# A gated recurrence with tanh for every gate, a later first group, and ScalarE's work cut into parts

## The edit

All sigmoids of the second mixer become tanh of half the argument; the missing 0.5 and +1 go into the biases (halved once), the scale and bias of the following functions, the scale 0.25 under the root, a `scalar_tensor_tensor` with +1 where a plain multiply stood, and 0.5 at the residual. GpSimd's multiply moves to VectorE. ScalarE applies the exponentials ahead of the tanh of the variance, and the root of a head comes in the head's own turn; `highs` places the rounding of weights between these parts. The first head's gates come at step 8, not 4.

```diff
-HEAD_EVERY, HEAD_FIRST, HEAD_LATE, SIDE_LATE = 6.5, 4, 6, 3
+HEAD_EVERY, HEAD_FIRST, GATES_TAKE = 6.5, 8, 2.5
+LRU_PARTS = (0, 4, 7)
+def head_step(h):
+    return HEAD_FIRST + int(HEAD_EVERY * h)
+def unit_begins(i):
+    at = KD * (i - M2["wp"][0] - 1)
+    return at + GATES_TAKE * sum(head_step(h) < at for h in range(HEADS))
+def gates_end(h):
+    return head_step(h) + GATES_TAKE * (h + 1)
...
 # GpSimd
-                for h in range(HEADS):
-                    q = h % 2
-                    pool.wait_ge(lru_gates, h + 1)
-                    pool.tensor_tensor(out=lru_i[:, q, :, :], in0=lru_i[:, q, :, :],
-                                       in1=xa[:, h:h + 1, :].broadcast_to([P, 2, S]), op=ALU.mult)\
-                        .then_inc(lru_ix, 1)
...
 # ScalarE
-                            last = act.activation(dst, XB[2 * d + n][:, :], ACT.Sigmoid, bias=vec[:, c:c + 1])
+                            last = act.activation(dst[:, d, :], XB[2 * d + n][:, :], ACT.Tanh, scale=0.5,
+                                                  bias=vec[:, c:c + 1])
...
-                        act.activation(lru_v[:, q, d, :], ut[:, d, :], ACT.Tanh, scale=lam[:, 0, c:c + 1])
-                    if h:
-                        lru_roots(h - 1)
-                    for d in range(2):
-                        c = d * HEADS + h
-                        act.activation(lru_a[:, q, d, :], ut[:, d, :], ACT.Exp, scale=lam[:, 1, c:c + 1])\
-                            .then_inc(lru_exp, 1)
+                    for n, func, dst, ready in ((1, ACT.Exp, lru_a, lru_exp), (0, ACT.Tanh, lru_v, lru_th)):
+                        for d in range(2):
+                            c = d * HEADS + h
+                            last = act.activation(dst[:, q, d, :], ut[:, d, :], func, scale=lam[:, n, c:c + 1],
+                                                  bias=lam[:, n, c:c + 1])
+                        last.then_inc(ready, 1)
...
+                for h in range(HEADS):
+                    highs(gates_end(h) + LRU_PARTS[0])
+                    waiting_gates()
+                    lru_functions(h)
+                    highs(gates_end(h) + LRU_PARTS[1])
+                    lru_roots(h)
+                    highs(gates_end(h) + LRU_PARTS[2])
...
 # VectorE
-                    dve.wait_ge(lru_exp, 2 * (h + 1))
+                    dve.wait_ge(lru_exp, h + 1)
                     then(tt(out=squares[:, :, :], in0=lru_a[:, q, :, :], in1=lru_a[:, q, :, :], op=ALU.mult))
+                    dve.wait_ge(lru_th, h + 1)
                     stt(out=v, in0=squares[:, :, :], scalar=1.0, in1=v, op0=ALU.add, op1=ALU.mult)\
                         .then_inc(lru_var, 1)
+                    i = lru_i[:, q, :, :]
+                    then(stt(out=i, in0=i, scalar=1.0, in1=xa[:, h:h + 1, :].broadcast_to([P, 2, S]),
+                             op0=ALU.add, op1=ALU.mult))
...
                 for h in range(HEADS):
-                    side_units(HEAD_FIRST + int(HEAD_EVERY * h))
+                    side_units(gates_end(h) + LRU_PARTS[0])
                     lru_variance(h)
-                    side_units(HEAD_FIRST + int(HEAD_EVERY * (h + 1)) + SIDE_LATE)
+                    side_units(gates_end(h) + LRU_PARTS[1])
                     lru_scans(h)
```

More of the change, by code:

```diff
@@ L61 @@
 M2_KIND = {i: (name, u) for name, at in M2.items() for u, i in enumerate(at)}
-HEAD_EVERY, HEAD_FIRST, HEAD_LATE, SIDE_LATE = 6.5, 4, 6, 3
+HEAD_EVERY, HEAD_FIRST, GATES_TAKE = 6.5, 8, 2.5
+LRU_PARTS = (0, 4, 7)
+def head_step(h):
+    return HEAD_FIRST + int(HEAD_EVERY * h)
 def head_slot(h):
-    at = HEAD_FIRST + int(HEAD_EVERY * h)
+    at = head_step(h)
     return M2["wp"][0] + 1 + at // KD, at % KD
+def unit_begins(i):
[3 more added lines that the diff above has]
+    return head_step(h) + GATES_TAKE * (h + 1)
 class Tally:
@@ L121, in rolled_on @@
         t.base, t.local, t.turn = t.base + (end - start - 1) * t.per, 0, None
-def head_turn(h):
-    i, k = head_slot(h)
-    return i + 1 + (k >= HEAD_LATE)
 def columns(names_widths):
@@ L392, in build @@
         lru_exp = sem("lru_exp")
-        lru_ix = sem("lru_ix")
+        lru_th = sem("lru_th")
         lru_var = sem("lru_var")
@@ L792, in gates @@
                         c = VECS["b_gate_2"] + b + 2 * u + m
-                        last = act.activation(dst[:, 2 * u + m, :], dst[:, 2 * u + m, :], ACT.Sigmoid,
+                        last = act.activation(dst[:, 2 * u + m, :], dst[:, 2 * u + m, :], ACT.Tanh, scale=0.5,
                                               bias=vec[:, c:c + 1])
@@ L803, in lru_functions @@
                     if h:
-                        act.wait_ge(lru_exp, 2 * h)
+                        act.wait_ge(lru_th, h)
                     act.wait_ge(lru_out, h + 1)
-                    for d in range(2):
-                        for n, (name, dst) in enumerate((("ba", ut[:, d, :]), ("bx", lru_i[:, q, d, :]))):
+                    for n, (name, dst) in enumerate((("ba", ut), ("bx", lru_i[:, q, :, :]))):
+                        for d in range(2):
                             c = VECS[name + "_" + "fb"[d] + "_2"] + h
-                            last = act.activation(dst, XB[2 * d + n][:, :], ACT.Sigmoid, bias=vec[:, c:c + 1])
+                            last = act.activation(dst[:, d, :], XB[2 * d + n][:, :], ACT.Tanh, scale=0.5,
+                                                  bias=vec[:, c:c + 1])
                     last.then_inc(lru_gates, 1)
@@ L826, in lru_roots, with highs, waiting_gates @@
                     act.wait_ge(lru_var, h + 1)
[L827 to L837, removed]
+                    act.activation(lru_v[:, q, :, :], lru_v[:, q, :, :], ACT.Sqrt, scale=0.25).then_inc(lru_root, 1)
+                units, waiting = list(range(M2_UNITS)), []
+                def highs(until):
+                    while units and unit_begins(units[0] - 1) <= until:
+                        i = units.pop(0)
+                        high(nb + i, 0, A[M2_KIND[i][0] + "2"].shape[-1])
+                        if i >= 2 and M2_KIND[i - 2][0] in ("ga", "gb"):
+                            waiting.append(M2_KIND[i - 2])
+                def waiting_gates():
+                    while waiting:
+                        gates(*waiting.pop(0))
+                for h in range(HEADS):
[5 more added lines that the diff above has]
+                    highs(gates_end(h) + LRU_PARTS[2])
+                while units:
+                    highs(unit_begins(units[0]))
+                    waiting_gates()
             n_gates = Tally(gate_in)
@@ L1613, in small_lru @@
                 then(tt(out=v(4), in0=v(4), in1=v(3), op=ALU.add))
-                ts(v(0), v(4), LRU_C, None, ALU.mult)
-                then(ts(v(1), v(4), -LRU_C, None, ALU.mult))
+                ts(v(0), v(4), 0.5 * LRU_C, None, ALU.mult)
+                ts(v(1), v(4), -0.5 * LRU_C, None, ALU.mult)
+                for name, width in (("b_gate_2", 2 * KD), ("ba_f_2", 4 * HEADS)):
+                    half = vec[:, VECS[name]:VECS[name] + width]
+                    last = ts(half, half, 0.5, None, ALU.mult)
+                then(last)
             def mixer2(nb):
@@ L1718, in pool_branch @@
                     for m in range(2):
-                        last = tt(out=gate_b[:, 2 * u + m, :], in0=bank_of(i, m), in1=gate_b[:, 2 * u + m, :],
-                                  op=ALU.mult)
+                        last = stt(out=gate_b[:, 2 * u + m, :], in0=gate_b[:, 2 * u + m, :], scalar=1.0,
+                                   in1=bank_of(i, m), op0=ALU.add, op1=ALU.mult)
                     freed(i, last)
@@ L1735, in lru_scans @@
                     v = lru_v[:, q, :, :]
-                    dve.wait_ge(lru_ix, h + 1)
                     dve.wait_ge(lru_root, h + 1)
@@ L1752, in merge @@
                     dve.wait_ge(gate2_ready, 4 + u // 2 + 1)
-                    freed(i, tt(out=sq[:, :], in0=bank_of(i, 0), in1=gate_a[:, u, :], op=ALU.mult))
+                    freed(i, stt(out=sq[:, :], in0=gate_a[:, u, :], scalar=1.0, in1=bank_of(i, 0),
+                                 op0=ALU.add, op1=ALU.mult))
                     then(tt(out=sq[:, :], in0=sq[:, :], in1=gate_b[:, u, :], op=ALU.add))
@@ L1762, in residual @@
                         m = 2 * u + n
-                        ins = tt(out=x[:, m, :], in0=bank_of(i, n), in1=x[:, m, :], op=ALU.add)
+                        ins = stt(out=x[:, m, :], in0=bank_of(i, n), scalar=0.5, in1=x[:, m, :],
+                                  op0=ALU.mult, op1=ALU.add)
                     freed(i, ins)
@@ L1804, in side_units @@
                 def side_units(until):
-                    while units and KD * (units[0] - M2["wp"][0]) <= until:
+                    while units and unit_begins(units[0] + 1) <= until:
                         name, u = M2_KIND[units.pop(0)]
@@ L1812, in mixer2 @@
                 for h in range(HEADS):
-                    side_units(HEAD_FIRST + int(HEAD_EVERY * h))
```

(5 more changed lines are left out.)

## The computation

```python
def rglru_direction(xc, wa, ba, wx, bx, lam, reverse):
    r = sigmoid(block_diag(xc, wa, ba))
    i = sigmoid(block_diag(xc, wx, bx))
    log_a = -LRU_C * r * softplus(-lam)
    a = exp(log_a)
    b_in = sqrt(-expm1(2.0 * log_a)) * (i * x32)
    _, h = lax.associative_scan(_lin_combine, (a, b_in), axis=1, reverse=reverse)
    return h
...
# second_block, up to the second mixer's residual
proj = rms_norm_2(x, g_mix) @ w_in
xa = depthwise_conv(u_a, conv_a_w, conv_a_b, 2)
y_a = (rglru_direction(xa, ..., False) + rglru_direction(xa, ..., True)) @ p_a
y_b = (block_diag(multiscale_pool(u_b), w_pool, b_pool) * pool_scale) @ p_b
gates = sigmoid(gate_logits)
merged = gates[..., :D] * y_a + gates[..., D:] * y_b
x = x + merged @ w_out
```

## Baseline

| what | before |
|---|---|
| time, median of 3 | 1897.84 us (1897.73 to 1899.55) |
| profiled execution | 1899.89 us, span 1898.1 us |
| TensorE busy | 1861.3 us (98%) |
| VectorE busy | 1235.6 us (65%) |
| ScalarE busy | 534.2 us (28%) |
| GpSimd busy | 46.3 us (2%) |

### One profiled run, no edit

The page is one execution under the profiler, slowest core; times in us unless marked ns, Lnnn a source line. Parts: engine busy times, 40 slices in busy tenths (PEclk is TensorE's granted clock), DMA queues, the critical chain, the costliest instruction groups (busy, mean ns, idle before and its releaser), DMA issues.

```text
span 1898.1 us, 21568 instructions
## 1 busy us (share of the span) xinstructions
PE 1861.3 (98%) x8620; PEld 1484.2 (78%) x8620; DVE 1235.6 (65%) x1658; ACT 534.2 (28%) x491; POOL 46.3 (2%) x67
## 2 busy tenths in 40 slices
PE   8999999999999999999999999989999999999997
PEld 6888888878788778888888888866678888788875
DVE  6764668666745586443344879958875788736874
ACT  5333221223332222222121111248851122112210
POOL 0000000000000000000000000012200000000000
PEclk9999999999999999999999999999999999999998
DMA  5224342571111332222221234222214322223222
GB/s 202 89 92 141 113 153 70 160 271 68 68 67 47 120 126 92 104 77 83 105 105 69 92 111 133 87 91 89 69 58 149 112 89 88 83 94 111 80 70 72
DMA packets 48133, 194.65 MB, mean 103 GB/s; under 512 B 6720, under 2 KB 15296, under 8 KB 33344
## 3 DMA queue, kind: packets, MB, share of 16 engines
q1 hardware_dynamic: 48064, 193.70, 29.7%
HBM read 180.84 MB, written 12.85 MB: 102 GB/s over the span
## 4 chain that ended last, share of the span: by engine, by line
PE 70%; issue 20%; DVE 8%; ACT 1%; DMA 0%; POOLq 0%; POOL 0%; DVEq 0%; SPq 0%; ACTq 0%
PE bank L926 21%; PE bank L928 21%; PE bank L927 21%; DVE wlo L1276 2%; PE xb L1201 2%; DVE squares L1741 0%; PE xb L1147 0%; DVE win L1670 0%; PE xb L1137 0%; PE bank L1043 0%; PE bank L1044 0%; PE bank L1045 0%; PE xb L1155 0%; PE xb L965 0%; DVE sq L1693 0%
## 5 line engine op out<-in xcount | busy, mean ns | idle before, releaser
L926 PE MATMUL bank<-uhi,whi 128*128 128x512 f32 x1552 | 623.0, 401 | 11.0 <-DVE wlo L2114 7.0
L928 PE MATMUL bank<-uhi,wlo 128*128 128x512 f32 x1552 | 616.8, 397 | 0.0
L927 PE MATMUL bank<-ulo,whi 128*128 128x512 f32 x1552 | 616.8, 397 | 0.0
L651 ACT ACTIVATE whi<-raw 128x2048 fp32r<-128x2048 f32 (+3 forms) x177 | 299.9, 1694 | 1074.4 <-PE bank L928 1051.5
L1276 DVE TENSOR_TENSOR wlo<-raw,whi 128x2048 fp32r<-128x2048 f32 (+3 forms) x177 | 357.6, 2021 | 85.1 <-ACT whi L651 82.9
L926 PEld LDWEIGHTS bank<-uhi,whi 128*128 128x128 f32 x1552 | 293.3, 189 | 84.3 <-issue 9.7
L928 PEld LDWEIGHTS bank<-uhi,wlo 128*128 128x128 f32 x1552 | 293.3, 189 | 71.5
L927 PEld LDWEIGHTS bank<-ulo,whi 128*128 128x128 f32 x1552 | 293.6, 189 | 70.9 <-issue 1.4
L926 PE MATMUL bank<-hhi,whi 128*128 128x512 f32 x528 | 209.7, 397 | 2.3 <-DVE hlo L1329 1.2
L927 PE MATMUL bank<-hlo,whi 128*128 128x512 f32 x528 | 209.3, 396 | 0.0
L928 PE MATMUL bank<-hhi,wlo 128*128 128x512 f32 x528 | 209.3, 396 | 0.0
(11 more groups left out here) (390 smaller groups left out, 1854.8 us busy)
## 6 DMA issues: line engine op xcount, KB each, us to landing
raw<-in_up SPq DMA_DIRECT2D x65, 1024.0 KB, 4.8
raw<-in_win SPq DMA_DIRECT2D x16, 1024.0 KB, 4.8
raw<-in_wout SPq DMA_DIRECT2D x8, 1024.0 KB, 4.8
raw<-in_down1a SPq DMA_DIRECT2D x8, 768.0 KB, 4.5
tab<-tab_kept SPq DMA_DIRECT2D x4, 1536.0 KB, 8.8
raw<-in_down2a SPq DMA_DIRECT2D x8, 768.0 KB, 4.3
raw<-in_down3a SPq DMA_DIRECT2D x8, 768.0 KB, 4.4
raw<-in_down1b SPq DMA_DIRECT2D x8, 640.0 KB, 3.9
```

What stands on the lines that cost most here:

```text
L651: act.activation(whi[s][:, 0:width], raw[s][:, 0:width], ACT.Copy).then_inc(w_hi, 1)
L926: pe.matmul(dst, wh, hi, start=first, stop=False)
L927: pe.matmul(dst, wh, lo, start=False, stop=False)
L928: return pe.matmul(dst, wl, hi, start=False, stop=last)
```

## On the chip

Change in run time: -0.82%.

| what | before | after |
|---|---|---|
| time, median | 1898.49 us (1897.73 to 1899.55, 4 runs) | 1883.22 us (1882.61 to 1883.68, 4 runs) |
| ratio, 95% interval | | 0.9918 [0.9906, 0.993] |
| profiled execution | 1899.89 us, span 1898.1 us | 1883.64 us, span 1881.9 us |
| TensorE busy | 1861.3 us | 1855.5 us |
| VectorE busy | 1235.6 us | 1243.5 us |

The span fell by 16.2 us. TensorE runs the same 8620 matmuls; its idle time (span less busy) fell from 36.8 to 26.4 us, that is by 10.4 us, and its busy time by 5.8 us. Nearly all of this second fall lies in the recurrence: ahead of it, TensorE was busy for the same time in both (1234.98 and 1234.95 us by 1246 us), and the matmuls that ran at a lower granted clock before run at the full one after.

The account below looks back on a forecast made before the run. TensorE was taken to set the pace, standing still only where another engine is late. Gains of 14.9 us, less a new wait of 4 to 6 us, gave about 9.5 us net: 1888.5 us, range 1883 to 1896 us.

Parts of the forecast that it names:

- What goes: 14.9 us: In the recurrence, TensorE's waits of 5.65, 3.76 and 0.99 us and the slow clock go, 14.9 us all together.
- The clock term: Matmuls behind TensorE's first two waits return to full clock: 2.8 us at the first, 0.24 x 7 at the second.
- Four steps as the length of the first wait: First group at step 8: four 1.4 us steps (5.6 us) of matmuls go ahead, the length of the 5.65 us wait.
- A new wait of 4 to 6 us at the end of the recurrence: TensorE waits 4 to 6 us anew, as the reading units' first low part comes behind the last group's scans.
- VectorE would have nearly no slack: With GpSimd's multiply added, VectorE has nearly no slack in a group's 6.5 steps of the recurrence.
- 12 us of multiplies counted as lost slack: VectorE gets GpSimd's multiply in the recurrence: ten operations at 1.2 us, 12 us in all, against the gain.
- ScalarE's merged roots and exponentials shorten a group's chain but free nothing by themselves: In the recurrence's groups, ScalarE's merged work makes each chain shorter; no separate gain was claimed for it.
- The multiply paid back in part: Moving it ends GpSimd's stretching of VectorE's work (1.43 against 1.23 us per operation), returning part of the 12 us.

## Looking back

### Why the prediction had the direction right and the size wrong

The forecast was 1888.5 us, a gain of about 9.5 us; the kernel measured 1883.22 us against 1898.49 us for the kernel before, a gain of 15.3 us. The main cause of the gain: three waits of TensorE in the second mixer's recurrence (5.65, 3.76 and 0.99 us) and the slow clock behind the first two are gone. TensorE's idle time fell by 10.4 us and the time of the same 8620 matmuls by 5.8 us. They are gone because VectorE, which makes the low parts of the weights that TensorE waits for, keeps up: its wait for the roots (ScalarE's square roots of each group's variance), 24.1 us before, is gone, so the low parts come in time even with the first group four steps later. Four runs, each with one part of the change taken back, show that each of these four is needed for the whole gain: with the first group back at step 4 the changed kernel took 1896.76 us, with the roots late again 1927.60 us, with sigmoid for the recurrence's gates 1894.89 us, and with the multiply on GpSimd again 1891.53 us.

**What goes: 14.9 us.** The forecast added up the three waits and the matmuls run at granted clocks of 0.61 and 0.76. All of it went; the gross sum of 14.9 us stands beside a measured 15.3 us between the medians. The clock term was a little small: 2.8 and 1.7 us were taken, and the matmuls' busy time fell by 5.8 us.

**Four steps as the length of the first wait.** Right in the changed kernel: the gates start at 1252.71 without a wait, and their eight matmuls take 3.59 us instead of 6.43 us. But the forecast took this for a gain that stands by itself. With step 8 put into the kernel before and nothing else, the time was 1908.17 us, 0.49% slower: the first wait went, and the waits for low parts grew from 5.0 to 18.3 us. With step 4 put back into the changed kernel it was 1896.76 us. The start pays only where VectorE keeps up.

**A new wait of 4 to 6 us at the end of the recurrence.** This is the step that failed: no wait came there. The last low part ahead of the units that read the recurrence ran on VectorE from 1386.54 for 1.49 us, behind the last scans as the forecast had it, and so was done at 1388.03; TensorE began those units at 1388.23:

```profile
1386.54 1.49 DVE L1292 TENSOR_TENSOR wlo<-raw,whi 128x1280 fp32r<-128x1280 f32 x1
```

The margin is 0.2 us. That VectorE would have nearly no slack was right: from 1264 to 1388 us it was busy for 116.66 of 124 us. That this little was enough, the forecast had no term for, and so small a margin is in part luck: with the multiply on GpSimd again the wait at this place was 4.1 us, and with sigmoid for the recurrence's gates 6.4 us.

**Behind that step: 12 us of multiplies counted as lost slack, and "ScalarE's merged roots and exponentials shorten a group's chain but free nothing by themselves".** VectorE took on 12.2 us of multiplies and lost 24.1 us of waiting for roots; the forecast counted the first and not the second. With the multiply alone moved to VectorE in the kernel before, its wait for roots fell from 24.1 to 14.1 us, so about 10 us of the work went into time in which it had stood idle, and the kernel took 1896.68 us, no longer than before. Two runs show what ScalarE's part frees in the changed kernel. With the root moved back into the next group's turn, it took 1927.60 us, VectorE waiting 45.6 us for roots (that edit adds table loads as well, so its size is not the old order's). With sigmoid back for the gates of the recurrence, the table loads ahead of the exponentials rose from 1 to 10, at 1.28 us each, and the kernel took 1894.89 us. Tanh and exponentials follow each other in the changed kernel's ScalarE rows with one load in ten groups. The Trainium skill's page "ScalarE: Activation LUTs", section "Table sets: the hidden batching unit", lists tanh in the set of the exponential and in that of the sigmoid; the trace agrees, as after a sigmoid each group's exponentials needed a load and after the gates' tanh only the first group's did.

**The multiply paid back in part.** Right in the kernel before: with the multiply moved and nothing else, VectorE's busy time rose by 8.4 us for 12.2 us of multiplies, so 3.8 us came back. Too cautious for the changed kernel, where all of it came back: with the multiply alone back on GpSimd it took 1891.53 us, and VectorE was busy for 4.8 us more with 12.2 us of work less. VectorE's operations beside GpSimd's grew by up to 2.1 us (a scan of 1.21 us took 3.36 us, a cast of 0.43 us took 2.52 us), more than the 1.22 us that VectorE needs for the multiply itself. The Trainium skill's page "SBUF — State Buffer", section "Who interferes with whom", says that VectorE's instructions with two SBUF inputs contend with a GpSimd instruction that reads SBUF; the stretched scan has two such inputs, so the trace agrees. Moved alone in the kernel before, the multiply brought 0.11%, since the roots still held VectorE up for 14.1 us.

What stays open: the parts do not add up one by one, and no run had ScalarE's new order, or tanh for the gates, alone in the kernel before, so how the 24.1 us divide between the order, the table loads and the moved multiply isn't settled. Nor was the new place of the rounding of weights between ScalarE's parts tried by itself.

### What to carry to other kernels

When an engine that feeds TensorE gets more work, count what it stops waiting for as well: here 12.2 us of work more and 24.1 us of waiting less left it with just enough room. Here the later start alone cost 0.49% and the moved multiply alone brought 0.11%, while the whole brought 0.8%, so look for what the stream needs as a whole before a part is dropped because it did not help by itself. Where an operation on GpSimd stretches its neighbours on VectorE by more than VectorE would take for it (here 17.0 us against 12.2 us), move it.

### What the runs showed of the hardware

- A GpSimd multiply of 2.4 to 2.9 us held up VectorE operations that ran beside it: by about 2.1 us a plain cast of one input (0.43 to 2.52 us) as well as a scan (1.21 to 3.36 us), by 0.9 us a low part (2.29 to 3.22 us) that began in its second half. Two gate products with one operand in a TensorE bank ran beside it in 1.28 us, as long as elsewhere.
- The exponentials over 128x512 took 715 ns before and 809 ns after, with a column as bias besides the column as scale: 94 ns for it. The Trainium skill's page "ScalarE: Activation LUTs", section "What ACT_TABLE_LOAD costs", gives about 93 ns for each such operand, and the trace agrees.
- A table load took 1283 ns, and the function behind it began at once (load at 1261.00, exponentials at 1262.29).
